# Shift and scale in four waves of 512 channels, with the first panel's products between them

## The edit

`w_ada` for shift and scale is cut otherwise: each group (wave) g now holds columns 512 g to 512 g + 511 of shift and the same of scale, so that it makes both for four chunks. In waves 1 to 3 TensorE takes pieces 1, 4, 6, 9, 11 and 14 (18 of the 64) as a product with silu(c) as the one stationary column, into one row of `psum_y`; ScalarE copies the row to SBUF and TensorE adds it to the columns. After each wave VectorE forms shift, gain and `h` for its four chunks, and the two pieces of the first panel that read them are split and multiplied during the next wave; the last two follow after wave 3. The eight slots of `w_ada` no longer include `raw`, and the first panel's weights are loaded between waves. Apart from this, `act2` holds its 258 live columns at an offset of 14 columns (LIVE0) in every job, and the base of `down_hi` moves from 192 to 64 bytes past a line of 256.

```diff
--- before.py
+++ after.py
@@ -52,8 +52,10 @@
 PANEL = 512
 LINE = 256
 MOVING = 64
-STILL = 192
+STILL = 64
 PITCH = 320
+ADA_SLOTS = 8
+ADA_PE = (1, 4, 6, 9, 11, 14)
 POOL_WINDOWS = (2, 4, 8, 16)
 TABLE_LN_EXP = 6
 TABLE_EXP_TANH = 0
@@ -126,7 +128,24 @@
 
 def ada_sums(M, g):
 
-    return (M.ada_first, M.ada_acc)[g // 2][:, (g % 2) * PIECE:(g % 2 + 1) * PIECE]
+    return M.ada_acc[:, (g % 2) * PIECE:(g % 2 + 1) * PIECE]
+
+
+def ada_on_pe(g, k):
+
+    return g > 0 and k in ADA_PE
+
+
+def ada_arrived(M, eng, g, k):
+
+    n = DC * g + k
+    eng.wait_ge(M.adaw_in[n % ADA_SLOTS], 16 * (n // ADA_SLOTS + 1))
+
+
+def ada_added(M, eng, g, k):
+
+    n = DC * g + k
+    eng.wait_ge(M.adaw_used[n % ADA_SLOTS], n // ADA_SLOTS + 1)
 
 
 class Chain:
@@ -180,8 +199,6 @@
...
     M.lo = [put(f"w_lo{s}", [P, PIECE], F32R) for s in range(SLOTS)]
-
-    M.ada_w = [*M.raw, *(put(f"ada_w{s}", [P, PIECE], offset=base + (8 + s) * PIECE * 4) for s in range(SLOTS))]
 
     M.rT = put("rT", [P, DC * ROWS])
 
@@ -212,7 +229,6 @@
     M.act_lo = put("act_lo", [P, DC * SEQ], F32R, act_at + DC * SEQ * 4)
     M.act2_hi = put("act2_hi", [P, DC * PITCH], F32R, act_at)
     M.act2_lo = put("act2_lo", [P, DC * PITCH], F32R, act_at + DC * PITCH * 4)
-    M.ada_first = put("ada_first", [P, D], offset=act_at)
 
 
     ada_at = act_at + 2 * DC * SEQ * 4
@@ -238,6 +254,9 @@
...
+    M.ada_row = put("ada_row", [1, PIECE], offset=store(5) - 4096)
+    M.ada_w = [put(f"ada_w{n}", [P, PIECE], offset=at_) for n, at_ in enumerate(
+        (*(ada_at + 4096 * n for n in range(4)), store(0), store(0) + 4096, store(6), store(6) + 4096))]
     M.relu = put("relu_logits", [P, 2 * 384], offset=store(6))
     M.qi_st = put("q_idx_staged", [P, 2 * SEQ], offset=store(6) + 3072)
     x = s_at + 7 * 8192
@@ -402,7 +421,9 @@
...
     M.adaw_in = [sem(f"adaw_in{n}") for n in range(8)]
-    M.adaw_used = sem("adaw_used")
+    M.adaw_used = [sem(f"adaw_used{n}") for n in range(8)]
+    M.ada_row_in = sem("ada_row_in")
+    M.ada_row_out = sem("ada_row_out")
     M.ada_in = [sem(f"ada_in{n}") for n in range(2)]
     M.ada_used = [sem(f"ada_used{n}") for n in range(2)]
 
@@ -449,11 +470,11 @@
         Job("u2", 2, 8, cols(w_in2, 3072 + HEADS), lambda k: act2(k, 0, ROWS), ROWS),
         Job("g2", 8, 8, cols(w_in2, 4096 + HEADS), lambda k: act2(k, LIVE0, LIVE), LIVE),
...
-        Job("pool_w", 1, 4, lambda i, j: pool_w[j], lambda k: act2(k, 0, LIVE), LIVE, 2, 256),
+        Job("pool_w", 1, 4, lambda i, j: pool_w[j], lambda k: act2(k, LIVE0, LIVE), LIVE, 2, 256),
         Job("attn_o3", 1, 4, cols(w_ao, 3 * PANEL), attn, LIVE),
-        Job("pool_o", 4, 4, cols(w_po, 0), lambda k: act2(8 + k, 0, LIVE), LIVE),
-        Job("out2", 4, 8, cols(w_out2, 0), lambda k: act2(k, 0, LIVE), LIVE),
-        Job("up", 22, 8, None, lambda k: act2(k, 0, LIVE), LIVE),
+        Job("pool_o", 4, 4, cols(w_po, 0), lambda k: act2(8 + k, LIVE0, LIVE), LIVE),
+        Job("out2", 4, 8, cols(w_out2, 0), lambda k: act2(k, LIVE0, LIVE), LIVE),
+        Job("up", 22, 8, None, lambda k: act2(k, LIVE0, LIVE), LIVE),
...
@@ -494,10 +515,26 @@
 
     sp.dma_start(M.c_rows[:, :], A["c"].rearrange("a (r c) -> (a r) c", c=P)).then_inc(M.c_in, 16)
     w_ada = A["w_ada"].rearrange("(k p) (t h c) -> k t h p c", p=P, t=3, h=2)
-    for n in range(4 * DC):
-        g, k = n // DC, n % DC
-        at_least(sp, M.adaw_used, n - 7)
-        sp.dma_start(M.ada_w[n % 8][:, :], w_ada[k, g // 2, g % 2]).then_inc(M.adaw_in[n % 8], 16)
+    modulation = A["w_ada"].rearrange("(k p) (t g c) -> k g p t c", p=P, t=3, g=4)
+    q0 = job["qidx0"]
+
+    def first_weights(j):
+        piece(M.raw[j % SLOTS][:, :].rearrange("p (k c) -> p k c", k=q0.kp), q0.src(0, j), j % SLOTS,
+              q0.raw0 + q0.turn(0, j))
+
+    for g in range(4):
+        for k in range(DC):
+            n = DC * g + k
+            s = n % ADA_SLOTS
+            if g == 3 and k == 12:
+                first_weights(6)
+                first_weights(7)
+            at_least(sp, M.adaw_used[s], n // ADA_SLOTS)
+            sp.dma_start(M.ada_w[s][:, :].rearrange("p (t c) -> p t c", t=2), modulation[k, g, :, 0:2]
+                         ).then_inc(M.adaw_in[s], 16)
+        if g < 3:
+            first_weights(2 * g)
+            first_weights(2 * g + 1)
 
 
     gates = w_ada[:, 2].rearrange("k h p c -> k p h c")
@@ -521,8 +558,6 @@
             return run
         return {3: [go(0)], 6: [go(1)]}
 
-    sp.wait_ge(M.adaw_used, 4 * DC - 4)
-    panel(job["qidx0"], 0)
     panel(job["strip"], 0)
     panel(job["qidx1"], 0, gate_pair(0))
     with sp.Fori(0, job["qk_a"].n) as i:
@@ -736,13 +771,13 @@
     ones, ident = M.ones, M.ident
     store = M.store
 
-    def panel(job, i, after={}, acts=None, pair=None, value=None):
+    def panel(job, i, after={}, acts=None, pair=None, value=None, part=None):
 
 
 
...
-        for j in range(job.J):
+        for j in range(job.J) if part is None else part:
             s = j % SLOTS
             pe.wait_ge(M.lo_ready[s], job.raw0 + job.turn(i, j) + 1)
             if acts is not None:
@@ -800,15 +835,41 @@
...
 
 
-    for g in range(4):
-        pe.wait_ge(M.adaw_used, DC * (g + 1))
+    def ada_pieces(g, ks):
+        for k in ks:
+            n = DC * g + k
+            ada_arrived(M, pe, g, k)
+            for half in range(2):
+                part = slice(half * 512, (half + 1) * 512)
+                ins = pe.matmul(M.Y[0:1, part], M.silu_c[:, k:k + 1], M.ada_w[n % ADA_SLOTS][:, part],
+                                start=k == ADA_PE[0], stop=k == ADA_PE[-1])
+            ins.then_inc(M.adaw_used[n % ADA_SLOTS], 1)
+        if ks[-1] == ADA_PE[-1]:
+            ada_added(M, pe, g, ADA_PE[-1])
+            pe.sem_inc(M.ada_row_in, 1)
+
+    def ada_columns(g):
+        ada_added(M, pe, g, DC - 1)
+        if g > 0:
+            pe.wait_ge(M.ada_row_out, g)
         for m in range(8):
-            ins = pe.matmul(M.X[:, 8 * g + m:8 * g + m + 1], ada_sums(M, g)[:, m * P:(m + 1) * P],
-                            ones[:, 0:1], start=True, stop=True)
+            out = M.X[:, 8 * g + m:8 * g + m + 1]
+            ins = pe.matmul(out, ada_sums(M, g)[:, m * P:(m + 1) * P], ones[:, 0:1], start=True, stop=g == 0)
+            if g > 0:
+                ins = pe.matmul(out, M.ada_row[:, m * P:(m + 1) * P], ones[0:1, 0:1], start=False, stop=True)
         ins.then_inc(M.ada_cols, 1)
 
-
-    panel(job["qidx0"], 0, acts=M.mk["qidx0"])
+    q0 = job["qidx0"]
+    ada_columns(0)
+    pe.wait_ge(M.cols, 2)
+    for g in range(1, 4):
+        if g > 1:
+            pe.wait_ge(M.ada_row_out, g - 1)
+        ada_pieces(g, ADA_PE[0:4])
+        panel(q0, 0, acts=M.mk["qidx0"], part=(2 * g - 2, 2 * g - 1))
+        ada_pieces(g, ADA_PE[4:6])
+        ada_columns(g)
+    panel(q0, 0, acts=M.mk["qidx0"], part=(6, 7))
     panel(job["strip"], 0)
 
     def k_idx_sums():
@@ -1271,7 +1332,7 @@
         return M.act_hi[:, SEQ * k:SEQ * k + SEQ]
 
     def hi2_of(k, n):
-        return M.act2_hi[:, PITCH * k:PITCH * k + n]
+        return M.act2_hi[:, PITCH * k + ROWS - n:PITCH * k + ROWS]
 
 
     def stored(job, i, tile, func=ACT.Copy, squares=None):
@@ -1292,7 +1353,15 @@
     q0, strip, q1 = job["qidx0"], job["strip"], job["qidx1"]
     h = pairs(8, "qidx0", lambda c: M.sq[:, (c % 4) * SEQ:(c % 4 + 1) * SEQ], hi_of,
               shift=lambda c: M.shift[:, c:c + 1], source=0)
-    panel(q0, 0, {n: [h[n]] for n in range(8)})
+
+    def ada_row(g):
+        def go():
+            act.wait_ge(M.ada_row_in, g)
+            act.activation(M.ada_row[:, :], M.Y[0:1, :], ACT.Copy).then_inc(M.ada_row_out, 1)
+        return go
+
+    panel(q0, 0, {0: [h[0]], 1: [h[1], ada_row(1)], 2: [h[2]], 3: [h[3], ada_row(2)], 4: [h[4]], 5: [h[5]],
+                  7: [ada_row(3), h[6], h[7]]})
     panel(strip, 0, {2: [stored(q0, 0, 0)]})
 
     def strip_stored():
@@ -1711,29 +1780,74 @@
     sq = lambda c: M.sq[:, (c % 4) * SEQ:(c % 4 + 1) * SEQ]
     part_hi = lambda k: M.act_hi[:, SEQ * k:SEQ * k + SEQ].bitcast(FP32)
     part_lo = lambda k: M.act_lo[:, SEQ * k:SEQ * k + SEQ]
-    part2_hi = lambda k, n: M.act2_hi[:, PITCH * k:PITCH * k + n].bitcast(FP32)
-    part2_lo = lambda k, n: M.act2_lo[:, PITCH * k:PITCH * k + n]
-
-
-    ch.step(dve.memset(M.ada_first[:, :], 0.0), wait=False)
-    ch.step(dve.memset(M.ada_acc[:, :], 0.0))
+    part2_hi = lambda k, n: M.act2_hi[:, PITCH * k + ROWS - n:PITCH * k + ROWS].bitcast(FP32)
+    part2_lo = lambda k, n: M.act2_lo[:, PITCH * k + ROWS - n:PITCH * k + ROWS]
+
+
     dve.wait_ge(M.consts, 1)
     dve.wait_ge(M.silu_c_done, 1)
-    for g in range(4):
+
+    def ada_pieces(g, ks):
         part = ada_sums(M, g)
-        for k in range(DC):
+        for k in ks:
             n = DC * g + k
-            dve.wait_ge(M.adaw_in[n % 8], 16 * (n // 8 + 1))
-            if k > 0:
-                dve.wait_ge(M.adaw_used, n)
```

(72 more changed lines are left out.)

## What the kernel has to compute

```python
def _hybrid_layer(x, c, w_ada, b_ada, g_norm, w_in, ...):
    mod = jax.nn.silu(c) @ w_ada + b_ada            # [1, 3 * 2048]
    shift, scale, gate = jnp.split(mod, 3, axis=-1)
    h = _rms_norm(x, g_norm) * (1.0 + scale[:, None, :]) + shift[:, None, :]
    proj = h @ w_in                                 # 2048 x 9296
    ...
    return x + gate[:, None, :] * y

def second_block(x, meta_tokens, mix_pre_g, w_in, ...):
    r = jnp.concatenate([meta, x], axis=1)          # 16 + 256 rows
    ...
        mix = mixer_block(rmsnorm(r, mix_pre_g[l]), ...)
        r = r + rmsnorm(mix, mix_post_g[l])
        ff = conv_ffn(rmsnorm(r, ffn_pre_g[l]), ...)  # 2048 -> 11264 -> 2048
        r = r + rmsnorm(ff, ffn_post_g[l])
    return r[:, N_META:]
```

## The kernel as it stood

| | |
|---|---|
| time, median of 3 | 2112.21 us |
| the profiled execution's own time | 2107.04 us |
| its span in the trace | 2105.2 us |
| PE (TensorE matmul) busy | 1991.2 us (95%) |
| DVE (VectorE) busy | 1281.6 us (61%) |
| ACT (ScalarE) busy | 989.8 us (47%) |
| PE busy, 40 slices of the span, in tenths | 4289999999999999999999998999999999999997 |
| granted PE clock, same slices, in tenths of full | 8599999999999999999999999999999999999998 |
| one sum of a 128x1024 `w_ada` piece on DVE (L1665) | 1284 ns |
| the two 128x512 f32 products of `squares` with ones (L835), full clock | 1.72 us |
| one first-panel matmul (L761 to L763) follows the one before it | 0.21 us at clock 0.50, 0.12 us at 1.00 |
| one `squares` chunk, one `act_hi` chunk, one `act_lo` chunk | 478, 502, 484 ns |

### Its profile

The page is one execution under the profiler, slowest core; times in us unless marked ns, Lnnn a source line. Parts: engine busy times, 40 slices in busy tenths (PEclk is TensorE's granted clock), DMA queues, the critical chain, the costliest instruction groups (busy, mean ns, idle before and its releaser), DMA issues.

```text
span 2105.2 us, 38795 instructions
## 1 busy us (share of the span) xinstructions
PE 1991.2 (95%) x15084; PEld 1889.0 (90%) x15084; DVE 1281.6 (61%) x1565; ACT 989.8 (47%) x1429; POOL 144.6 (7%) x151
## 2 busy tenths in 40 slices
PE   4289999999999999999999998999999999999997
PEld 2189999999998999988989998899999999988885
DVE  7886886675666544444457654655665665654544
ACT  3055555555644544444445454644444444444443
POOL 0000000000002000000004221000000000000000
PEclk8599999999999999999999999999999999999998
DMA  9966665575555566545444555366566656655553
GB/s 376 349 210 235 245 200 159 168 273 157 158 183 154 174 177 178 162 140 146 143 139 153 191 186 170 92 184 183 171 185 185 180 176 185 205 188 185 186 189 120
DMA packets 179903, 391.62 MB, mean 186 GB/s; under 512 B 11955, under 2 KB 17632, under 8 KB 177376
## 3 DMA queue, kind: packets, MB, share of 16 engines
q1 hardware_dynamic: 178800, 388.03, 58.0%
q10 hardware_dynamic: 1024, 2.51, 0.3%
HBM read 388.39 MB, written 2.10 MB: 185 GB/s over the span
## 4 chain that ended last, share of the span: by engine, by line
PE 90%; DVE 6%; ACT 2%; issue 1%; DMA 1%; SPq 0%; DVEq 0%; POOLq 0%; POOL 0%; ACTq 0%
PE acc L761 20%; PE acc L762 20%; PE acc L763 20%; PE psum_y L762 2%; PE psum_x L761 2%; PE psum_x L763 2%; PE psum_y L763 2%; PE psum_y L761 2%; PE psum_x L762 2%; DVE ada_acc L1665 2%; PE acc L1131 2%; PE acc L1130 2%; PE acc L1129 2%; DMA ada_w<-in_w_ada 1%; DVE ada_first L1665 1%
## 5 line engine op out<-in xcount | busy, mean ns | idle before, releaser
L1671 DVE TENSOR_TENSOR w_lo<-raw,w_hi 128x1024 fp32r<-128x1024 f32 (+1 forms) x644 | 813.5, 1271 | 712.6 <-ACT w_hi L1178 709.0
L1178 ACT ACTIVATE w_hi<-raw 128x1024 fp32r<-128x1024 f32 (+1 forms) x644 | 675.2, 1050 | 899.0 <-PE acc L763 580.5
L761 PE MATMUL acc<-act_hi,w_lo 128*128 128x258 f32 (+2 forms) x3424 | 978.5, 286 | 17.2 <-issue 9.3
L762 PE MATMUL acc<-act_lo,w_hi 128*128 128x258 f32 (+2 forms) x3424 | 968.3, 283 | 0.0
L763 PE MATMUL acc<-act_hi,w_hi 128*128 128x258 f32 (+2 forms) x3424 | 968.0, 283 | 0.0
L761 PEld LDWEIGHTS acc<-act_hi,w_lo 128*128 128x128 f32 x3424 | 651.8, 190 | 28.1 <-issue 26.6
L762 PEld LDWEIGHTS acc<-act_lo,w_hi 128*128 128x128 f32 x3424 | 651.1, 190 | 0.7 <-issue 0.5
L763 PEld LDWEIGHTS acc<-act_hi,w_hi 128*128 128x128 f32 x3424 | 650.6, 190 | 0.0
L762 PE MATMUL psum_y<-act_lo,w_hi 128*128 128x258 f32 x352 | 100.7, 286 | 0.0
L761 PE MATMUL psum_x<-act_hi,w_lo 128*128 128x258 f32 x352 | 100.4, 285 | 0.0
L763 PE MATMUL psum_x<-act_hi,w_hi 128*128 128x258 f32 x352 | 100.3, 285 | 0.0
(11 more groups left out here) (293 smaller groups left out, 2186.1 us busy)
## 6 DMA issues: line engine op xcount, KB each, us to landing
raw<-in_w_in SPq DMA_DIRECT2D x272, 512.0 KB, 3.7
raw<-in_w_ffn_up SPq DMA_DIRECT2D x176, 512.0 KB, 3.8
raw<-in_w_ffn_down SPq DMA_DIRECT2D x88, 512.0 KB, 3.6
raw<-in_w_out SPq DMA_DIRECT2D x64, 512.0 KB, 4.2
raw<-in_w_ada SPq DMA_DIRECT2D x32, 512.0 KB, 8.4
ada_w<-in_w_ada SPq DMA_DIRECT2D x32, 512.0 KB, 8.3
ada_x<-in_w_ada SPq DMA_DIRECT2D x16, 1024.0 KB, 6.4
raw<-in_w_attn_o SPq DMA_DIRECT2D x16, 512.0 KB, 3.6
```

Source lines behind the costliest of these rows:

```text
L761: pe.matmul(out, w_lo, a_hi, start=c == 0, stop=False)
L762: pe.matmul(out, w_hi, a_lo, start=False, stop=False)
L1178: act.activation(M.hi[s][:, 0:job.width], M.raw[s][:, 0:job.width], ACT.Copy).then_inc(M.hi_ready[s], 1)
L1671: dve.tensor_tensor(M.lo[s][:, 0:job.width], M.raw[s][:, 0:job.width], M.hi[s][:, 0:job.width].bitcast(FP32), ALU.subtract).then_inc(M.lo_ ...
```

## A guess before measuring

The prediction took loading to set the head's pace and subtracted 13 us for the head and 5 us for the activations' offset, with nothing for `down_hi`: 2112 - 13 - 5 = 2094 us, range 2083 to 2107.

## Timing with the edit

New time over old: 0.9964, so close to no change.

The kernel after took 2104.96 us (median of seven runs, 2104.14 to 2106.8), beside 2112.59 for the kernel before (seven runs, 2110.73 to 2116.84). The ratio is 0.9964, with a 95% interval of 0.9953 to 0.9975: 7.6 us, or 0.36%, faster. The profiled execution took 2104.38 us, its span is 2102.6 us.

What follows compares the result with a forecast made beforehand.

Steps and rivals of the forecast that it cites:

- The head: Start of the kernel through the first panel: its end moves from near 136 to about 121 us, 15 us, counted as 13.
- Loading sets the pace of a wave: Head: a wave's 18 pieces load in 23.2 us against VectorE's 21; the last piece lands at 105 to 106 us.
- a ragged TensorE or a held slot: Head: expected to cost a little, so 13 us were counted instead of 15.
- The rate of 406 GB/s: Head: loads, at 406 GB/s from 40 to 95 us before, were priced at 1.29 us a piece.
- The tail, at full clock: Behind the last piece: sum 1.4, columns with added row 4, shift and gain 0.6, four chunks 3.2, 48 matmuls 5.7 us.
- From piece 20 at 39.7 us: Head loads: 43 more pieces and six to eight panel weights at 1.29 us put the last at 105 to 106 us.
- at 3.55 us a piece: First panel before the change: VectorE paces it at 3.55 us a piece, where 24 matmuls need 2.8.
- The way to the other side: Head: TensorE at clock 0.50, waves 37 against 23 us, head's end about 150, kernel 2126 us; slower by over 0.3%: 0.07.
- The activations' offset: Outside the head: some 5,400 matmuls of `up`, `out2` and the pool gain up to 8 us, counted as 5.
- Moving `down_hi`: Address change outside the head, counted as nothing.

## Review

### Why the prediction missed

**The head, counted at 13 us, gave nothing.** With the waves and TensorE's pieces alone, without the new addresses, the kernel took 2111.14 us beside 2110.85 for the kernel before (ratio 1.0002, 0.9991 to 1.0014). The prediction had the first panel end at about 121 us; in the trace after it ended at 137.5, and at 136 before the change. Three terms of its sum were too small, and one held:

- *Loading sets the pace of a wave, and the last piece lands at 105 to 106 us.* That would have put the end of VectorE's last sum at 107.4 us; it ended at 119.0. TensorE and its column sums set the pace. After each wave TensorE adds VectorE's sums over the partitions into columns, and the change put a second product, of the added row, beside each of the eight. Such a column sum took 6.1 to 7.5 us in the trace after, and the clock fell to 0.50 in the middle of it. It took 3.6 us at the end of `w_ada` before, all at clock 0.50. The next wave's first piece for TensorE waits behind it and keeps its slot: the loader stood up to 8.7 us, and loading fell to 95 GB/s near 72 and 97 GB/s near 100 us. With the added row's products left out, a column sum took 1.9 us, the clock stayed at 1.00 in waves 2 and 3, the holes were gone, and the last sum ended at 112.8 us. The strip, the panel behind the first, then began at 126.03 us, 12.0 earlier than after and 10.6 earlier than before; by the ratios (0.9932, with an interval of 0.9913 to 0.9951, against 0.9964, 0.9953 to 0.9975) the kernel gained 6.8 us. This is the main cause of the lost gain in the head. The prediction priced these column sums in a wave only for its bad case, and set 2 us aside for a ragged TensorE or a held slot.
- *The rate of 406 GB/s.* A piece of `w_ada` is now two runs of 2 KB a partition instead of one of 4 KB, and loading ran at 387. At 0.524 MB a piece that is 1.355 us instead of 1.29, 4.6 us over 72 pieces. That would cover most of the 5.4 us by which the last sum, even without the added row, ended later than forecast. Reading 4 KB runs brought the rate back and the last sum 3.0 us earlier in the trace, with no gain in the times (ratio 0.9970 against 0.9964, the intervals overlap). The prediction had taken the rate from a stretch of 4 KB runs.
- *The tail, at full clock.* The columns with the added row, counted at 4 us, took 6.9, and the last 48 matmuls, counted at 0.12 us each or 5.7, took 8.4, since both ran mostly at clock 0.50. The 0.6 and 3.2 us for shift, gain and four chunks held: 3.1 together.

The sum of these: 11.6 + 2.9 - 0.7 + 2.7 = 16.5 us, which is the way from 121 to 137.5.

Two smaller slips stand in the same sum. From piece 20 at 39.7 us, 49 to 51 pieces at 1.29 us end at 103 to 105.5 us, so 105 to 106 is its slow end. And VectorE alone did not pace the first panel before, at 3.55 us a piece: the round went through `w_lo` and `squares` on VectorE and then `act_hi` (0.91 us) and `w_hi` (0.96 us) on ScalarE, and VectorE was busy 20.49 of the 25 us from 105 to 130. Neither changes the outcome.

The way to the other side that the prediction named, TensorE at clock 0.50 with slots held, is what happened, but in part: the granted clock was 0.83 from 60 to 80 us and 0.76 from 80 to 100, and from one column sum to the next it took 26.0 us (63.29 to 89.29) and 29.7 us (89.29 to 119.03) instead of 37. At full clock TensorE's load in a wave, put together from the trace after, is 6 x 1.88 + 5.6 + 5 = 22 us of the 23.2 that loading was given, with no room for a stall.

**The activations' offset, counted at 5 us, was right in kind, and in size partly by luck.** The step was read from `g2`, which already ran its matmuls at 119.0 ns against 120.7 in `up`. After the change `up` took 482.0 us instead of 485.3 and the stages from `pool_w` to the sums behind `out2` 155.6 instead of 157.4: 5.1 us. In every kernel that was run, `up` had 482.0 to 482.1 with the offset and 485.3 to 485.4 without. But 1.7 ns on 5,400 matmuls is 9.2 us, where the prediction wrote up to 8; `up` gained only 0.8 ns on each of its 4,224, and the 5 came of a discount without a stated reason. No kernel had the offset alone: both address changes together took 2101.98 us and `down_hi` alone 2104.93, with intervals that overlap, so the 5.1 us are the traces' figure.

**Moving `down_hi`, counted as nothing, brought 4.6 us.** The last stage, `down`, took 235.5 us instead of 240.1, and with this single constant changed the kernel took 2104.93 us beside 2110.85 (ratio 0.9969, 0.9957 to 0.9981). The prediction gave no reason for the nothing, with an address change of the same sort in front of it.

**The main cause of the measured 7.6 us** is therefore the two address changes: alone, on the kernel before, they gave 2101.98 us beside 2110.85, ratio 0.9955 (0.9941 to 0.9968). The predicted 2094 us added them to a gain in the head that was not there. That 2104.96 us still lies within 2083 to 2107, and on the side that was forecast, is luck for the most part: the waves, which were to bring 13 of the 18 us, brought none, and nearly half of the 9.7 us that the stages gained came from the term counted as nothing. Why an address makes a TensorE product faster was not tested; the traces show only that it does.

### What to carry to other kernels

When work goes to an idle TensorE, price the small products that hand its result back at both clock levels, and see what stands behind them in every engine's program order. Here eight of them after each wave used up what the waves and the 18 moved pieces could gain: without them the panel behind the first began 12.0 us earlier. Giving TensorE later pieces of each wave instead only moved the loader's wait, from 30.8 us for TensorE and 15.1 for VectorE to 8.1 and 42.6. Where a kernel is bound by the pace of its matmuls, compare the start-to-start time of equal shapes between stages, since a difference of 1 or 2% may be an operand's address; one constant was worth 4.6 us of `down` here.

### What the runs showed of the hardware

- **A TensorE that is busier can have the lower clock.** From 60 to 80 us it was busy 18.39 us of 20 at a granted clock of 0.83 with the added row, and 14.15 us of 20 at 1.00 without it. With the added row the clock fell during the column sum (0.62 from 66 to 68 us, 0.50 from 68 to 70) and was back at 1.00 from 74 to 76 us, during the products with pieces of `w_ada`; TensorE was busy 2.00 us of 2 in all of these. The Trainium skill, "TensorE: Matmul & The Clock Gate", section "Part 1: The HAM clock gate", has the default state throttled and activity releasing the throttle. The trace of the kernel before agrees, with 1.54 us busy of 20 and the clock at 0.50; in the head after the change, the busy time of the profile did not tell the clock.
- **The start address of an operand changes the pace of matmuls.** With the stationary operands `down_hi` and `down_lo` at 64 instead of 192 bytes past a line of 256, products of 512 columns followed one another at 2.74 us / 12 = 228 ns instead of 2.80 / 12 = 233. The moving operand's does as well: `up` took 482.0 us with its activations 14 columns in, and 485.3 without. The Trainium skill, in "Step-by-step: what each phase is for" of the same page, gives weight loads and moving reads separate SBUF ports, so that one takes no bandwidth from the other. No run here tests that; the address had its price all the same.
- **Runs of 2 KB from HBM loaded at 387 GB/s where runs of 4 KB loaded at 407**, 5% less, with the queue full in both (DMA share 1.05 and 1.02). The Trainium skill, "DMA: Bandwidth & Descriptors", section "Why small descriptors are slow (HBM only)", states a fixed cost of about 3 cycles a packet beside one per 32 bytes. An estimate from that page, with this cost alone, is 2 x (64 + 3) = 134 against 128 + 3 = 131 cycles for 4 KB, 2.3%. The trace agrees in direction and has twice the size, and the measurement decides.
